# A fourth chunk of the second block's first projection as seven products

## What was changed

Chunk 6 (values of the dilated windows) joins `P_SEVENS`: its sums are made after chunk 5, its products run after those of chunk 7, and its four plain halves go from between the first attention units. The halves of chunk 0 stand there now, so that three halves fewer lie between the first unit's logits and the last of its group. The sums of chunk 6 use the places of chunk 5's.

```diff
-P_SEVENS = (4, 5, 7)
+P_SEVENS = (4, 5, 7, 6)
...
-    s = [("pw", 4), ("pw", 5)] + ps(4) + [("pk", 4), ("pw", 7), ("sg", 1)] + ps(5) + [("pk", 5), ("sg", 2)] + turns(4, 5, 6)
-    s += ps(7) + [("pk", 7)] + turns(7, 8, 9) + [("sg", 3), ("tb",)]
-    p6, p0, p1, p2 = [p(c, 0) + p(c, 1) for c in (6, 0, 1, 2)]
-    s += [p6[0], p6[1], ("dl", 0), p6[2], ("dl", 1), ("dn", 0), p6[3], ("dl", 2), ("dn", 1), ("nb",)]
-    s += [p0[0], ("dt", 0), p0[1], ("dl", 3), ("dn", 2), p0[2], ("dt", 1), p0[3], ("dp", 0), ("dn", 3), ("dt", 2)]
+    s = [("pw", 4), ("pw", 5)] + ps(4) + [("pk", 4), ("pw", 7), ("sg", 1)] + ps(5) + [("pk", 5), ("pw", 6), ("sg", 2)]
+    s += turns(4, 5, 6) + ps(7) + [("pk", 7)] + ps(6)[:4] + turns(7) + ps(6)[4:] + [("pk", 6)] + turns(8, 9) + [("sg", 3), ("tb",)]
+    p0, p1, p2 = [p(c, 0) + p(c, 1) for c in (0, 1, 2)]
+    s += [p0[0], ("dl", 0), p0[1], ("dl", 1), ("dn", 0), p0[2], ("dl", 2), ("dn", 1), ("nb",)]
+    s += [p0[3], ("dt", 0), ("dl", 3), ("dn", 2), ("dt", 1), ("dp", 0), ("dn", 3), ("dt", 2)]
...
-            three = (own_flat[:, 0:1024], aux_flat[:, 1024:2048], own_flat[:, 3072:4096]) if c == 5 else \
+            three = (own_flat[:, 0:1024], aux_flat[:, 1024:2048], own_flat[:, 3072:4096]) if c in (5, 6) else \
...
-                        pe.wait_ge(p_rows_copied, 3)
-                        wait_freed([(2, "p", 6, i) for i in range(NT)])
+                        pe.wait_ge(p_rows_copied, len(P_SEVENS))
```

## The computation

```python
h = rms_norm_2(x, g_mix[l])                      # x: 256 tokens x 1024
qa, ka, va, qd, kd, vd, qm = jnp.split(h @ w_in[l], IN_SPLITS, axis=-1)   # w_in: 1024 x 4096
qa, ka, qd, kd, qm = (rms_norm_2 of each head with its gain)
out_na  = neighborhood_attention(qa, ka, va, na_rpb[l])
out_dil = (three dilated windows of qd, kd, vd, merged by their softmax sums)
out_mem = (attention of qm over 256 memory rows)
x = x + jnp.concatenate([out_na, out_dil, out_mem], axis=-1) @ w_out[l]
x = x + hierarchical_moe(rms_norm_2(x, g_ffn[l]), ...)    # 32 experts, each 1024 x 512 x 2 and 512 x 1024
```

## Baseline

| | before |
|---|---|
| time, median of 3 runs | 1598.48 us (1598.16 to 1599.77) |
| profiled execution's own time | 1599.52 us |
| its span | 1597.7 us |
| TensorE matmul busy | 1465.1 us (92%) |
| VectorE / ScalarE busy | 740.9 us / 314.8 us |
| granted TensorE clock, mean | 0.957 |
| mean DMA rate | 238 GB/s |

### One profiled run, no edit

One profiled execution on the slowest core, in us unless ns is written; L12 is line 12 of the kernel. 1 busy time (PEld: TensorE's weight loads), 2 busy tenths in 40 slices (PEclk: granted clock), 3 DMA queues, 4 the chain that ended last, 5 costly groups with the idle time before them and its releaser, 6 DMA issues.

```text
span 1597.7 us, 19690 instructions
## 1 busy us (share of the span) xinstructions
PE 1465.1 (92%) x8156; PEld 1006.0 (63%) x8156; DVE 740.9 (46%) x1465; ACT 314.8 (20%) x655; POOL 22.7 (1%) x41
## 2 busy tenths in 40 slices
PE   8999999999999999999999999999999576576578
PEld 5587889999544788898999445755554133133132
DVE  3646576766666646567666656544331000001001
ACT  2234431122001125430222001334410000000000
POOL 0000000000000000000000002200000000000000
PEclk9999999999999999999999999999999788788789
DMA  9547224454443633334444446755799999999997
GB/s 321 187 159 237 95 101 153 161 182 179 158 167 110 218 130 135 106 106 158 158 161 181 186 158 196 232 185 184 288 381 425 427 427 425 428 427 426 427 419 313
DMA packets 114921, 380.17 MB, mean 238 GB/s; under 512 B 10836, under 2 KB 23252, under 8 KB 104144
## 3 DMA queue, kind: packets, MB, share of 16 engines
q1 hardware_dynamic: 111952, 369.53, 60.7%
q0 software_dynamic: 2880, 9.36, 1.9%
HBM read 377.25 MB, written 5.73 MB: 240 GB/s over the span
## 4 chain that ended last, share of the span: by engine, by line
PE 32%; DMA 17%; SPq 1%; DVE 0%; ACT 0%; issue 0%; DVEq 0%
DMA ring<-in_w 17%; PE bank L1495 6%; PE bank L1541 6%; PE bank L1151 4%; PE bank L1692 4%; PE bank L1261 2%; PE bank L1590 2%; PE bank L1718 1%; SPq L928 1%; PE bank L1751 1%; PE bank L1187 1%; PE bank L1213 1%; PE bank L1200 1%; PE bank L1714 1%; PE bank L1648 0%; PE bank L1681 0%
## 5 line engine op out<-in xcount | busy, mean ns | idle before, releaser
L1144 PE MATMUL bank<-hT,ring 128*128 128x256 f32 x832 | 185.4, 381 | 0.0
L1144 PEld LDWEIGHTS bank<-hT,ring 128*128 128x128 f32 x832 | 156.0, 190 | 21.9 <-issue 1.0
L1692 PE MATMUL bank<-ring,region 128*32 128x512 f32 x208 | 115.7, 720 | 50.2 <-DMA region<-in_w 50.2
L1692 PE MATMUL bank<-region 128*32 128x512 f32 x512 | 115.8, 720 | 42.9 <-DMA ring<-in_w 42.9
L1541 PE MATMUL bank<-region 128*128 128x512 f32 x320 | 140.6, 592 | 0.0
L1541 PEld LDWEIGHTS bank<-region 128*128 128x128 f32 x320 | 60.5, 190 | 74.6 <-issue 74.6
L1495 PE MATMUL bank<-region 128*128 128x128 f32 x768 | 100.5, 275 | 0.0
L1495 PEld LDWEIGHTS bank<-region 128*128 128x128 f32 x768 | 93.0, 192 | 0.0
L1692 PEld LDWEIGHTS bank<-region 128*32 128x32 f32 x512 | 28.8, 129 | 87.4 <-issue 87.4
L1692 PEld LDWEIGHTS bank<-ring,region 128*32 128x32 f32 x208 | 25.7, 129 | 85.0 <-issue 85.0
L1751 PE MATMUL bank<-region 128*32 128x512 f32 x192 | 61.9, 748 | 15.7 <-DMA hT<-in_w 13.9
(11 more groups left out here) (486 smaller groups left out, 2413.7 us busy)
## 6 DMA issues: line engine op xcount, KB each, us to landing
region<-in_w SPq DMA_DIRECT2D x43, 2048.0 KB, 38.6
ring<-in_w SPq DMA_DIRECT2D x30, 2048.0 KB, 37.5
ring<-in_w_in SPq DMA_DIRECT2D x26, 2048.0 KB, 8.4
ring<-in_w_up SPq DMA_DIRECT2D x16, 2048.0 KB, 8.3
ring<-in_w_down SPq DMA_DIRECT2D x32, 1024.0 KB, 6.4
own_slot<-in_w SPq DMA_DIRECT2D x7, 2048.0 KB, 43.5
ring<-in_w_out SPq DMA_DIRECT2D x6, 2048.0 KB, 7.8
region<-in_w SPq DMA_DIRECT2D x22, 512.0 KB, 9.0
```

The source lines that it names most:

```text
L1144: t = mm(b[:, 0:T], w[:, k, :], act[:, k, :], start=(k == 0), stop=(k == KD - 1))
L1692: t = mm(b[32 * e:32 * e + 32, :], xg[:, k, 32 * e:32 * e + 32], four[e][c][:, 512 * (k % 2):512 * (k % 2) + 512], start=(k == 0), stop=(k ...
```

## Timing with the edit

Run time stayed within half a per cent, up by 0.2%.

| | before | after |
|---|---|---|
| time, median of 18 runs | 1598.59 us (1597.85 to 1599.80) | 1602.04 us (1601.00 to 1603.01) |
| ratio, 95% interval | | 1.002 [1.0013, 1.0027] |
| span of the profiled execution | 1597.7 us | 1598.8 us |
| TensorE matmul busy | 1465.1 us | 1457.1 us |
| VectorE busy | 740.9 us | 747.8 us |

The change made the kernel 3.45 us slower (1602.04 - 1598.59). The last line of the table, from the records of the two profiled executions, accounts for it: 134.44 - 130.95 = 3.49 us.

The account below looks back on a forecast made before the run. The prediction took TensorE to bound the stage where the change acts, with shifts reaching the end whole. Losses of 4.8 us less savings of 2.8 us gave 2.0 us later: 1598.5 + 2.0 = 1600.5 us, range 1597.3 to 1603.7.

Parts of the forecast that it names:

- TensorE binds the stage, and a shift of it reaches the end whole: From projection to attention start: TensorE runs almost without gaps and the expert stream starts as memory frees, so shifts pass whole.
- The seven products save 1.7 us: Chunk 6 on TensorE: four plain halves cost 13.8 us, seven products 12.1 us, so 1.7 us less.
- VectorE's sums for the products hid: VectorE's four weight sums and the corner sums were forecast to run beside TensorE's products and hide.
- A wait of 1.07 us before the third unit's logits: TensorE's wait for ScalarE's copy of chunk 6 was to go, saving 1.07 us.
- 0.8 us for the bank of chunk 0's first rows: Before the second unit's logits: VectorE frees that bank 0.75 us after TensorE fills it, costing 0.8 us.
- 3.3 us for that of its second rows: Before the first unit's transposes: VectorE copies after the second unit's normalisation and the mask addition, leaving TensorE 3.3 us idle.
- 0.3 us for the third unit's normalisation: A later wait among the first attention units, forecast to add 0.3 us.
- Losses of about 4.8 us together: Forecast total added between the first attention units: the three new waits plus small edges, about 4.8 us.
- small edges: Unspecified small losses, placed nowhere exactly, that with the three new waits bring the forecast losses to about 4.8 us.
- Within 0.2% as the likeliest case: Whole kernel time: within 0.2% of before given chance 0.71, against 0.21 for slower and 0.08 for faster.

## Review

### Why the prediction was right in its direction and short in its size

The main cause of the measured 3.45 us is a 3.30 us wait of TensorE for a PSUM bank that VectorE empties late, because its copy stands behind a 3.35 us mask addition, together with the lower TensorE clock that followed this wait (1.4 us). With the mask addition alone moved forward on VectorE, the wait was 0.41 us, the clock stayed at 1.00, and the kernel took 1597.95 us in place of 1602.04.

- *TensorE binds the stage, and a shift of it reaches the end whole.* Right, as far as medians show it. The stage, from the first plain matmul of the projection to the fifth unit's first logits, grew by 3.49 us and the time by 3.45. Over the changed kernel and four variants of it (the mask addition earlier, the wait filled, chunk 6 plain with and without filling) the two differences agree within 0.6 us. The expert stream keeps its rate (425 to 428 GB/s in eight full slices of 40 us) and fills later.
- *The seven products save 1.7 us.* Right. In the chain a chunk takes 12.09 us as products and 13.76 us plain; with chunk 6 as plain halves ahead of the attention, and the wait filled with idle matmuls in both kernels, the stage was 1.65 us longer and the time 1.56 us. VectorE's sums for the products hid, as predicted: TensorE waited for none of them.
- *A wait of 1.07 us before the third unit's logits, for ScalarE's copy of chunk 6, goes.* Right: no wait for that copy is left.
- *The waits that come: 0.8 us for the bank of chunk 0's first rows, 3.3 us for that of its second rows, 0.3 us for the third unit's normalisation.* Right within 0.15 us: 0.94, 3.30 and 0.42 us in the trace. The walk through the order in which six banks are given out, set against VectorE's list, was worth its trouble, since none of the three exists in the kernel before.
- *Losses of about 4.8 us together.* Too small: this is the step that failed in its size. They came to 6.2 us (the 3.49 us by which the stage grew, and 1.65 and 1.07 us saved). The three named waits make 4.4 us of the 4.8; for the other 0.4 us of "small edges" the prediction gives no row, and the waits measured 4.66 us. What it lacked is the clock: the sum took every instruction behind the waits at its length of before. After the long wait the granted clock stood at 0.62 over 4 us of full work; eight transposes took 1.97 us in place of 1.09, twelve logits 2.12 in place of 1.57, 1.43 us together. With the wait filled by four idle matmuls, which end it no sooner, the kernel took 1600.70 us, 1.34 us less, close to the 1600.5 us that was forecast without a lower clock. With the clock, the sum is 0.94 + 3.30 + 0.42 + 1.43 - 1.7 - 1.07 = 3.3 us, against 3.49 in the trace.
- *Within 0.2% as the likeliest case.* Not settled: the medians give 0.22% slower, and the interval of 0.13 to 0.27% holds the bound.

The Trainium skill, in "TensorE: Matmul & The Clock Gate", Part 1, says that the engine's default is the throttled clock, and that activity releases it. This case's trace agrees for the changed kernel: 1.00 up to the wait, 0.62 behind it in spite of full work, then 1.00 again, and no fall where idle matmuls filled the wait. The same part of the Trainium skill says of the slow matmuls at a kernel's start that their number varies from run to run. Behind the wait, the records vary too: the changed kernel lost 1.43 us in one execution and 1.64 us in the other, and the kernel with chunk 6 as plain halves ahead of the attention kept 1.00 behind an equal wait (3.31 and 3.30 us) in both executions recorded.

The Trainium skill, in "Perfetto Trace Analysis", section "Matmuls", advises to let independent matmul groups go round different PSUM banks, so that emptying one overlaps the next group's matmuls. The kernel does this with six, and the trace shows the limit of it: in the new order the bank of chunk 0's second rows came round to the first unit's transposes while VectorE, which empties it, was in a 3.35 us mask addition, and TensorE waited 3.30 us.

### What to carry to other kernels

Work that stands between dependent steps is filling as well as work: before it is made cheaper or moved away, follow which engine empties the banks that it used to separate, and what long instruction stands ahead of that copy in the engine's order. Here ScalarE emptied the banks of the halves that went, and VectorE those of the halves that took their place. A long instruction that nobody waits for (here a mask addition whose result was wanted some 47 us later) can become the critical one when the list is reordered around it; moved to where no copy that TensorE waits for queued behind it, it gave 4.1 us back (1602.04 to 1597.95 us). An idle time of TensorE of some 3 us can cost more than itself: in two of four recorded executions with such a wait, the work behind it took up to 1.8 times its length for some microseconds, 1.4 to 1.6 us in all.

### What the runs showed of the hardware

A wait of 3.30 us between stretches of full work was followed by a granted clock of 0.62 and 0.58 over the next 4 us in the two executions recorded of the changed kernel (1.43 and 1.64 us lost), while a wait of the same length in the kernel with chunk 6 plain left it at 1.00, twice. That idleness matters is shown by the wait filled with idle matmuls: it gave 1.34 us back in the changed kernel, and left the stage of the other as long as it was (134.66 and 134.65 us); what decides between the two stays open.
